# Group norm behind a scan: the four rows of squares added on GpSimd, and the first group's sum, power, spread and scaling inside the last scan step

## The chip, the cores and the metric

One core of one Trainium2 chip runs the kernel. The metric is device time in microseconds (us). The engines are TensorE (PE in the profile; its weight loads are PEld), VectorE (DVE), ScalarE (ACT), GpSimd (POOL) and SyncE (SP, which only issues DMAs here; ScalarE and GpSimd issue some too). Each engine works through its own queue in order and waits on semaphores.

## The reference

One layer of a hybrid encoder over 1024 prompt and 64 sample tokens (1088 together), 1024 channels. The part at issue is the end of branch B, after the chunked state-space scan:

```python
y = (y_diag + y_off) + d_skip[:, None] * xs            # the scan's output
y = y.reshape(b, L, D_INNER) * silu(z)                 # D_INNER = 2048
yg = y.reshape(b, L, N_SSM_GROUPS, D_INNER // N_SSM_GROUPS)      # 4 groups of 512 channels
yg = yg * lax.rsqrt(jnp.mean(yg * yg, axis=-1, keepdims=True) + EPS)
y = yg.reshape(b, L, D_INNER) * norm_w
b_out = y @ w_branch_b                                 # 2048 -> 1024
```

So per group and token 512 squares are summed, the sum becomes a reciprocal root, and the group is scaled with it before the projection. All arithmetic is fp32; matrix products are made as three passes over high and low parts (`w_hi`, `w_lo`, `act_a_hi`, `act_a_lo`), each part made by a ScalarE copy and a DVE subtraction.

## The kernel before

Activations lie with channels on the 128 partitions and tokens along the row, so a group of 512 channels is four tiles of 128 x 1088, and a sum over a group's channels goes over partitions and over four tiles.

**Scan.** For each of 4 groups there are 9 chunks (8 of 128 prompt tokens, one of 64 sample tokens). In a step (`ssd_step` on TensorE and DVE) TensorE makes the products of one chunk (`ssd_products`), the transposes of the next one (`ssd_tokens`, banks 3 and 4), and two sub-blocks of another matrix product (`third_of`, 24 matmuls each, banks 0 to 2), which fill its time. DVE makes the operands and carries the state (`yg` times `z_in`, state decay, `x_end`, `c_dec`, `mix`). GpSimd masks the decay with one select per chunk (`causal`, L658), ahead of the step. ScalarE makes the exponentials, and copies the finished banks to `gp`, stored to DRAM as `gp_s`. Finished `yg` tiles go to DRAM (`y_c`). The last scan step is group 3, chunk 8.

**Group norm of group g.** `y_again(g)` (SP) loads the group's four tiles into `y_in`. `group_norm(g, 0)` (ScalarE, L976) squares them into `ysq`. `group_sum(g)` (TensorE, L1483) adds over partitions and over the four tiles: for each of 9 chunks four matmuls with the squares as weights and a single column of ones, into column c of bank 3. The trace holds two records for each such fp32 matmul, 72 in all. `group_variance(g)` (DVE, L1986) scales the sums, `tokens_rms(g)` (GpSimd, L684) raises them to -0.5, `spread_rms(g)` (TensorE, L1500) spreads the tokens' factors over the partitions into banks 4 to 6, `y_norm(g, f)` (DVE, L1991) multiplies tile f with them, `group_norm(g, 2)` and `(g, 3)` (ScalarE, L982) copy the high parts, `y_low(g, f)` (DVE, L1998) subtracts for the low parts.

**Projection.** For each group four weight units (q = 0 to 3) of two pieces (m = 0, 1): piece 2q + m is three sub-blocks (banks 0 to 2; 368, 368 and 352 tokens) of 12 matmuls, made by `thirds` (L1264). DVE evacuates each bank into `acc` (L2064 for group 0, L2067 later, adding), and between the pieces does its other work in a fixed order: `w_lo` of the next unit (L1677), the pooling branch's `window_sums` (pieces 0 and 3; one to four additions of 1117 elements) and `means` (pieces 1 and 4), and for the next group `group_variance` (piece 2), `y_norm` and `y_low` (pieces 3 to 6). TensorE does `group_sum(g + 1)` after unit 0 and `spread_rms(g + 1)` after unit 1. ScalarE squares the next group during unit 0. GpSimd issues the pooling branch's loads and stores (`pool_in`, `pool_out`) and makes the powers.

The first group can hide behind nothing: all of its chain but the squares stands between the scan's end and the first projection matmul, which also waits for all four `y_low`.

Of the kernel before, what the change touches and what calls it, by code (L numbers as in the profile page):

```python
# [17 lines left out]
F32 = mybir.dt.float32  # L18
F32R = mybir.dt.float32r
ALU = mybir.AluOpType  # L20
# [3 lines left out]
P = 128  # L24
D = 1024
KT = D // P
SEQ, DEC = 1024, 64
# [21 lines left out]
def build(nc, A, O):  # L49
# [325 lines left out]
    with blk as block:  # L375
# [236 lines left out]
        def _(pool):  # L612
# [40 lines left out]
            def causal(g, j, k):  # L653

                pool.wait_ge(chunk_in[k], (g * 3 + j) * 64 + 64)
                pool.wait_ge(v_mix, g * NCH + j * 3 + k)
                pool.sem_inc(mask_turn, 1)
                pool.affine_select(out=decay[:, :, :], in_=acs_in[k][:, :, :], compare_op=ALU.is_ge, fill=-1e30, base=0,  # L658
                                   pattern=[[0, HPG], [1, CH]], channel_multiplier=-1).then_inc(masked, 1)

            def store_state(q, g):
                pool.wait_ge(edge_v, g * 2 + q + 1)
                pool.dma_start(ssm_out[q][g], state_out[q][:, :, :]).then_inc(edge_store[q], 16)

            for g in range(GROUPS):
                for k in range(3):
                    causal(g, 0, k)
                if g:
                    store_state(1, g - 1)
                    pool.wait_ge(edge_t, g * 3)  # L670
                pool.dma_start(state_in[:, :, :], ssm_in[g]).then_inc(st_in, 16)
                with pool.Fori(1, 3) as j:
                    for k in range(3):
                        causal(g, j, k)
                store_state(0, g)
            store_state(1, GROUPS - 1)

            def tokens_rms(g):
                if g:
# [5 lines left out]
                        .then_inc(rms_pow, 1)  # L685

            tokens_rms(0)

            pool.wait_ge(tails_v, 2)
            for q, k in enumerate((3, 6)):  # L690
# [10 lines left out]
            def pool_out(j):  # L701
                pool.wait_ge(pl_vec, PL_DONE[j])
                src = [pool_s0, pool_s1][(j // 2) % 2]
                pool.dma_start(gp_s[j][:, 0:SEQ], src[:, PW:PW + SEQ]).then_inc(pl_store, 16)
                pool.dma_start(gp_s[j][:, SEQ:T], src[:, at_s:at_s + DEC]).then_inc(pl_store, 16)
# [7 lines left out]
                pool.wait_ge(y_store[k], 12 * 16)  # L713
            pool_in(0)
            for g in range(GROUPS):
                pool_out(2 * g)
                pool_in(2 * g + 1)
                if g < GROUPS - 1:
                    tokens_rms(g + 1)
                pool_out(2 * g + 1)  # L720
                if g < GROUPS - 1:
                    pool_in(2 * g + 2)
# [531 lines left out]

        @block.tensor
        def _(pe):
            def thirds(ph, s0, steps):


                for n, (o, w) in enumerate(SUBS):  # L1260
                    wait_bank(ph, s0, n)
                    for k, (wt, at_) in enumerate(steps):
                        for q, (a, b) in enumerate(PASSES):
                            e = pe.matmul(PS[:, n, 0:w], wt[a], at_[b][:, o:o + w],  # L1264
                                          start=(k == 0 and q == 0), stop=(k == len(steps) - 1 and q == 2))
                    e.then_inc(mm[ph], 1)
                return e
# [176 lines left out]
            def state_turn(g, want):  # L1444
# [3 lines left out]
                    e = pe.transpose(PS[:, 7, f * P:(f + 1) * P], state[:, 2 * f:2 * f + 2, :], ident[:, :])  # L1448
                e.then_inc(edge_t, 1)

            def ssd_step(g, j, k, c, ahead):

                b = g * 3 + j
                ssd_products(g, j, k, c)
                if ahead:
                    ssd_tokens(*ahead)
                third_of(b, 2 * k)
                if c == NCH - 2:

                    state_turn(g, 9)  # L1460
                    pe.wait_ge(st_in, g * 16 + 16)
                    for f in range(4):
                        e = pe.transpose(PS[:, 5, f * P:(f + 1) * P], state_in[:, f, :], ident[:, :])
                    e.then_inc(edge_t, 1)
                if c == NCH - 1:
                    state_turn(g, 11)
                third_of(b, 2 * k + 1)

            def group(g, last):
# [8 lines left out]
                group(g, False)  # L1478
            group(GROUPS - 1, True)

            def group_sum(g):

                pe.wait_ge(ysq_ready, 4 * g + 4)  # L1483
                if g:
                    pe.wait_ge(rms_vec, 2 * g)
                for c in range(NCH):
                    L = CH if c < NCH - 1 else DEC
                    for f in range(4):
                        e = pe.matmul(PS[0:L, 3, c:c + 1], ysq[:, f, c * CH:c * CH + L], ones[:, 0:1],  # L1489
                                      start=(f == 0), stop=(f == 3))  # L1490
                e.then_inc(gs_mm, 1)

            def spread_rms(g):

                pe.wait_ge(rms_pow, 2 * g + 2)
                if g:
                    pe.wait_ge(yn_ready, 4 * g)
                for c in range(NCH):
                    L = CH if c < NCH - 1 else DEC
                    e = pe.matmul(PS[:, 4 + c // 4, (c % 4) * CH:(c % 4) * CH + L],  # L1500
                                  rms_g[0:L, c:c + 1].broadcast_to([L, P]), ident[0:L, 0:L], start=True, stop=True)
                e.then_inc(rms_wide, 1)

            group_sum(0)
            pe.wait_ge(yg_ready, NCH * GROUPS + 3)
            spread_rms(0)

            pe.wait_ge(edge_v, 2 * GROUPS)
            for q in range(2):
                e = pe.transpose(PS[0:3 * CT, 7, q * P:(q + 1) * P], conv_tail[:, q, :, :], ident[:, :])  # L1510
            e.then_inc(tails_t, 1)

            for g in range(GROUPS):
                pe.wait_ge(yb_lo, 4 * g + 4)
                for q in range(4):
                    v = q % 2
                    unit_ready(U_B + 4 * g + q)
                    for m in range(2):
                        thirds("brb", 24 * g + 6 * q + 3 * m,
                               [(cols(v, k, 256, m * P), tile_of(act_a, 4 * (g % 2) + k)) for k in range(4)])  # L1520
                    if q == 0 and g < GROUPS - 1:
                        group_sum(g + 1)
                    if q == 1 and g < GROUPS - 1:
                        spread_rms(g + 1)

# [148 lines left out]
        def _(dve):  # L1674
# [235 lines left out]
            def chunk_operands(g, j, k):  # L1910
# [11 lines left out]
                dve.tensor_tensor(mix[:, :, :], decay[:, :, :], PS[:, 4, P:2 * P].unsqueeze(1).broadcast_to([P, HPG, CH]),  # L1922
                                  ALU.mult).then_inc(v_mix, 1)

            def ssd_step(g, j, k, c, ahead):
                t = g * NCH + j * 3 + k
                dve.wait_ge(ssd_b, t + 1)
# [4 lines left out]
                e.then_inc(v_skip, 1)  # L1932
                dve.wait_ge(v_skip, t + 1)
                dve.tensor_tensor(yg[k][:, :, :], yg[k][:, :, :], z_in[k][:, :, :], ALU.mult).then_inc(yg_ready, 1)
                dve.wait_ge(state_ready, g * 11 + (j * 3 + k + 1 if c < 8 else 10))
                dve.tensor_tensor(state[:, :, :], state[:, :, :], head_col(bdec_tab, g, j, k), ALU.mult).then_inc(v_s0, 1)
                dve.wait_ge(v_s0, t + 1)
# [40 lines left out]
            group(GROUPS - 1, True)  # L1978


            def group_variance(g):
                if g:
                    dve.wait_ge(rms_pow, 2 * g)
                dve.wait_ge(gs_mm, g + 1)
                for r, c in [(P, slice(0, NCH - 1)), (DEC, slice(NCH - 1, NCH))]:
                    dve.tensor_scalar(rms_v[0:r, c], PS[0:r, 3, c], 1.0 / 512, EPS, ALU.mult, ALU.add).then_inc(rms_vec, 1)  # L1986

            def y_norm(g, f):
                v = g % 2
                dve.wait_ge(rms_wide, g + 1)  # L1990
                dve.scalar_tensor_tensor(y_in[v][:, f, :], y_in[v][:, f, :], cols_vec[:, 72 + 4 * g + f:73 + 4 * g + f],  # L1991
                                         PS[:, 4:7, :].rearrange("p b l -> p (b l)")[:, 0:T], ALU.mult, ALU.mult)\
                   .then_inc(yn_ready, 1)

            def y_low(g, f):
                v = g % 2
                dve.wait_ge(yb_hi, 4 * g + f + 1)
                dve.tensor_tensor(act_a[1][:, 4 * v + f, :], y_in[v][:, f, :],  # L1998
                                  act_a[0][:, 4 * v + f, :].bitcast(F32), ALU.subtract).then_inc(yb_lo, 1)

            dve.wait_ge(mm_free["ssd"], 75)
            dve.sem_inc(mm_free["brb"], 3)
            group_variance(0)
            for f in range(4):
                y_norm(0, f)
                if f:
                    y_low(0, f - 1)
            y_low(0, 3)
            for q in range(2):
                dve.wait_ge(edge_store[q], 16 * GROUPS)  # L2010
                dve.wait_ge(gp_store[q], 12 * 16)
# [43 lines left out]
            for g in range(GROUPS):  # L2055
                for q in range(4):
                    lo(U_B + 4 * g + q + 1, 1 - q % 2)
                    for m in range(2):
# [14 lines left out]
                            means(2 * g + piece // 4)  # L2073
                        if g < GROUPS - 1 and piece == 2:
                            group_variance(g + 1)
                        if g < GROUPS - 1 and 3 <= piece < 7:
                            y_norm(g + 1, piece - 3)
                        if g < GROUPS - 1 and 3 < piece < 7:
                            y_low(g + 1, piece - 4)
                        if g < GROUPS - 1 and piece == 6:  # L2080
                            y_low(g + 1, 3)


            dve.sem_inc(mm_free["pool"], 3)
# [351 lines left out]
```

## Time and profile before

| | us |
|---|---|
| median of the 3 runs shown | 2306.92 (2301.56 to 2308.63) |
| the profiled execution, its time | 2303.43 |
| its span in the trace | 2301.6 |
| TensorE busy in the span | 2175.6 (95%) |
| DVE busy | 1323.3 (57%) |
| ScalarE busy | 754.7 (33%) |
| GpSimd busy | 132.8 (6%) |

The mean granted TensorE clock of the profiled execution was 0.974 of full speed. Times in the rows below count from the start of the span. A busy TensorE is not one at its peak: its records stay busy at half clock and with a single column as well.

### The profile page before, as it was taken

How to read it: one execution, taken by the hardware profiler on the slowest of the kernel's cores; microseconds unless marked ns; L12 is line 12 of the kernel's file. 1: busy time of each engine (PE TensorE's matmuls, PEld its weight loads, DVE VectorE, ACT ScalarE, POOL GpSimd, SP SyncE). 2: the span in 40 equal slices, each digit the busy share in tenths (PEclk: the TensorE clock that was granted, in tenths of full speed). 3: DMA queues.
4: the chain of work that ended last, by engine and by line, in shares of the span. 5: the costliest groups of instructions: out<-in, count | busy, mean ns of one | idle time of the engine just before them, and what ended most of it. 6: DMA issues, size and time to landing. Idle time of an engine off the chain costs nothing.

```text
span 2301.6 us, 37609 instructions
## 1 busy us (share of the span) xinstructions
PE 2175.6 (95%) x14488; PEld 2095.1 (91%) x14488; DVE 1323.3 (57%) x2044; ACT 754.7 (33%) x1235; POOL 132.8 (6%) x185
## 2 busy tenths in 40 slices
PE   3999999997899999989999899999999999999997
PEld 2999999996899999979999798779999999999997
DVE  2677455554566666644557546556566666554554
ACT  4322222222444444421121424223323223234443
POOL 1000000000111111001010000000000000000110
PEclk9999999998899999988899999999999999999999
DMA  7556433333656666733232343434222221295663
GB/s 258 150 170 182 115 87 97 97 96 95 194 176 195 188 187 204 231 100 97 70 112 81 132 152 112 156 109 157 75 67 83 74 92 57 79 310 172 187 187 105
DMA packets 327513, 315.67 MB, mean 137 GB/s; under 512 B 15939, under 2 KB 284165, under 8 KB 326399
## 3 DMA queue, kind: packets, MB, share of 16 engines
q1 hardware_dynamic: 266144, 244.94, 34.7%
q10 hardware_dynamic: 53343, 41.84, 5.7%
q0 software_dynamic: 7936, 27.66, 3.2%
q8 instruction: 60, 0.98, 0.2%
q14 instruction: 30, 0.25, 0.0%
HBM read 235.47 MB, written 78.92 MB: 137 GB/s over the span
## 4 chain that ended last, share of the span: by engine, by line
PE 82%; issue 7%; DVE 6%; ACT 2%; DMA 2%; POOL 1%; ACTq 0%; SPq 0%; DVEq 0%; POOLq 0%
PE PS L1264 27%; PE PS L1611 18%; PE PS L1440 12%; PE PS L1649 9%; PE PS L1556 3%; PE PS L1428 3%; PE PS L1489 2%; PE PS L1421 1%; PE PS L1349 1%; PE PS L1409 1%; DVE ada_sum L1734 1%; DMA x<-h_s 1%; DMA bc_head<-in_d_skip 1%; PE PS L1500 0%; DVE pool_s L2038 0%
## 5 line engine op out<-in xcount | busy, mean ns | idle before, releaser
L1264 PE MATMUL PS<-act_a_hi,w_hi 128*128 128x368 f32 (+1 forms) x1296 | 430.2, 332 | 14.4 <-DVE act_a_lo L1998 9.6
L1264 PE MATMUL PS<-act_a_hi,w_lo 128*128 128x368 f32 (+1 forms) x1296 | 427.5, 330 | 0.0
L1264 PE MATMUL PS<-act_a_lo,w_hi 128*128 128x368 f32 (+1 forms) x1296 | 427.2, 330 | 0.0
L1677 DVE TENSOR_TENSOR w_lo<-w_raw,w_hi 128x1024 fp32r<-128x1024 f32 x94 | 120.4, 1280 | 267.9 <-ACT w_hi L773 267.6
L1264 PEld LDWEIGHTS PS<-act_a_hi,w_hi 128*128 128x128 f32 x1296 | 246.6, 190 | 20.0 <-DVE act_a_lo L1998 10.0
L1264 PEld LDWEIGHTS PS<-act_a_lo,w_hi 128*128 128x128 f32 x1296 | 246.6, 190 | 0.0
L1264 PEld LDWEIGHTS PS<-act_a_hi,w_lo 128*128 128x128 f32 x1296 | 246.4, 190 | 0.0
L1440 PE MATMUL PS<-act_a_hi,w_hi 128*128 128x368 f32 (+1 forms) x576 | 192.5, 334 | 0.0
L1440 PE MATMUL PS<-act_a_lo,w_hi 128*128 128x368 f32 (+1 forms) x576 | 188.9, 328 | 0.0
L1440 PE MATMUL PS<-act_a_hi,w_lo 128*128 128x368 f32 (+1 forms) x576 | 188.6, 327 | 0.0
L1611 PE MATMUL PS<-act_b_hi,blk_hi 128*128 128x272 f32 x640 | 184.3, 288 | 3.2 <-DVE g_val L2189 3.2
L1611 PE MATMUL PS<-act_b_hi,blk_lo 128*128 128x272 f32 x640 | 184.7, 289 | 0.0
L1611 PE MATMUL PS<-act_b_lo,blk_hi 128*128 128x272 f32 x640 | 184.4, 288 | 0.0
L773 ACT ACTIVATE w_hi<-w_raw 128x1024 fp32r<-128x1024 f32 x94 | 99.5, 1059 | 253.4 <-PE PS L1264 207.4
L1649 PE MATMUL PS<-f_b,w_hi 128*128 128x384 f32 (+1 forms) x576 | 140.1, 326 | 3.0 <-DVE w_lo L2322 3.0
L1611 PE MATMUL PS<-t_hi,blk_hi 128*128 128x272 f32 x480 | 138.2, 288 | 0.0
L1611 PE MATMUL PS<-t_hi,blk_lo 128*128 128x272 f32 x480 | 138.2, 288 | 0.0
L1611 PE MATMUL PS<-t_lo,blk_hi 128*128 128x272 f32 x480 | 138.1, 288 | 0.0
L1611 PEld LDWEIGHTS PS<-act_b_hi,blk_hi 128*128 128x128 f32 x640 | 120.6, 189 | 3.5 <-issue 3.5
L1611 PEld LDWEIGHTS PS<-act_b_lo,blk_hi 128*128 128x128 f32 x640 | 120.5, 188 | 0.0
L1611 PEld LDWEIGHTS PS<-act_b_hi,blk_lo 128*128 128x128 f32 x640 | 120.4, 188 | 0.0
L1649 PE MATMUL PS<-f_a,w_hi 128*128 128x384 f32 (+1 forms) x480 | 117.9, 329 | 0.6 <-DVE w_lo L2322 0.6
(310 smaller groups left out, 4509.4 us busy)
## 6 DMA issues: line engine op xcount, KB each, us to landing
w_raw<-in_w_in SPq DMA_DIRECT2D x64, 512.0 KB, 4.9
acs_in<-acs_c SPq DMA_DIRECT2D x36, 512.0 KB, 5.7
w_raw<-in_w_ffn_down SPq DMA_DIRECT2D x34, 512.0 KB, 4.1
ada<-in_w_ada SPq DMA_DIRECT2D x16, 1024.0 KB, 5.7
d_raw<-in_w_ffn_down SPq DMA_DIRECT2D x32, 512.0 KB, 4.2
gp_s<-gp ACTq DMA_DIRECT2D x24, 544.0 KB, 4.5
f_s<-g_val POOLq DMA_DIRECT2D x22, 544.0 KB, 3.6
pair_raw<-in_w_ffn_gate SPq DMA_DIRECT2D x10, 1024.0 KB, 6.8
```

Source lines behind the costliest of these rows:

```text
L773: act.activation(w_split[v][0][:, :], w_raw[v][:, :], ACT.Copy).then_inc(hi_ready, 1)
L1264: e = pe.matmul(PS[:, n, 0:w], wt[a], at_[b][:, o:o + w], start=(k == 0 and q == 0), stop=(k == len(steps) - 1 and q == 2))
L1349: e = pe.matmul(PS[:, b, 0:w], w_split[v][a][:, k * P:(k + 1) * P], act_a[c][:, k, o:o + w], start=(k == 0 and p_ == 0), stop=(k == KT - 1 ...
L1409: pe.transpose(PS[:, 3, f * P:(f + 1) * P], xs_in[k][:, f, :], ident[:, :])
L1421: pe.matmul(PS[:, 7, :], b_tok[:, :], x_end[:, :, :], start=True, stop=True)
L1428: e = pe.matmul(PS[q * HD:(q + 1) * HD, 6, f * CH:(f + 1) * CH], lhs[:, h, :], rhs[:, h, :], start=first, stop=not first)
L1440: e = pe.matmul(PS[:, n, 0:w], w_split[v][a][:, k * P:(k + 1) * P], act_a[c][:, k, o:o + w], start=(k == 0 and p_ == 0), stop=(k == KT - 1 ...
L1489: e = pe.matmul(PS[0:L, 3, c:c + 1], ysq[:, f, c * CH:c * CH + L], ones[:, 0:1], start=(f == 0), stop=(f == 3))
L1556: e = pe.matmul(PS[0:L, 2 * (t % 2) + h, :], act_b[b][:, k, t * CH:t * CH + L], wo_res[k // 4][a][:, k % 4, h * 512:(h + 1) * 512], start= ...
L1611: e = pe.matmul(PS[:, b + s, 0:HT // 2], w_block[j][a][:, k, :], MOVING[j][c][s][:, k, :], start=(k == 0 and q == 0), stop=(k == 3 and q = ...
L1649: e = pe.matmul(PS[:, 4 * h + m, 0:w], w_split[v][a][:, k * 512 + m * P:k * 512 + (m + 1) * P], f_tiles(c, 2 * j + k, 1, w).rearrange("p o ...
L1677: dve.tensor_tensor(w_split[v][1][:, :], w_raw[v][:, :], w_split[v][0][:, :].bitcast(F32), ALU.subtract)\
```

## The change

GpSimd adds the four tiles of squares to one, in two additions (two tiles onto two, then one onto one). `group_sum` then needs 9 matmuls in place of 36. For group 0 GpSimd adds behind its last select of the scan, and in the last scan step TensorE does `group_sum(0)` where the transposes of a next chunk would stand, and `spread_rms(0)` between the step's two other sub-blocks; DVE does `group_variance(0)` between the output product and the state decay of that step, and the four `y_norm(0, f)` right behind it. The projection of group 0 waits for one `y_low` at a time. GpSimd's store of the last state moves behind `tokens_rms(0)`. In the projection GpSimd adds for group g + 1 at the head of group g, ahead of `pool_out(2g)`; `group_sum(g + 1)` moves behind piece 2; three `y_norm` stand at piece 4, one and two `y_low` at piece 5, two `y_low` at piece 6.

```diff
@@ gpsimd
+            def square_sums(g):
+                for q, (n, after) in enumerate(((2, 4), (1, 5))):
+                    pool.wait_ge(ysq_ready, 6 * g + after)
+                    pool.tensor_tensor(ysq[:, 0:n, :], ysq[:, 0:n, :], ysq[:, n:2 * n, :], ALU.add).then_inc(ysq_ready, 1)
...
                 with pool.Fori(1, 3) as j:
                     for k in range(3):
                         causal(g, j, k)
+                if g == GROUPS - 1:
+                    square_sums(0)
                 store_state(0, g)
-            store_state(1, GROUPS - 1)
...
             tokens_rms(0)
+            store_state(1, GROUPS - 1)
...
             for g in range(GROUPS):
+                if g < GROUPS - 1:
+                    square_sums(g + 1)
                 pool_out(2 * g)
@@ tensor
-            def thirds(ph, s0, steps):
+            def thirds(ph, s0, steps, ready=None):
...
                     for k, (wt, at_) in enumerate(steps):
+                        if n == 0 and ready is not None:
+                            pe.wait_ge(yb_lo, ready + k + 1)
...
             def group_sum(g):
-                pe.wait_ge(ysq_ready, 4 * g + 4)
+                pe.wait_ge(ysq_ready, 6 * g + 6)
...
-                    for f in range(4):
-                        e = pe.matmul(PS[0:L, 3, c:c + 1], ysq[:, f, c * CH:c * CH + L], ones[:, 0:1],
-                                      start=(f == 0), stop=(f == 3))
+                    e = pe.matmul(PS[0:L, 3, c:c + 1], ysq[:, 0, c * CH:c * CH + L], ones[:, 0:1], start=True, stop=True)
...
             def ssd_step(g, j, k, c, ahead):
                 ssd_products(g, j, k, c)
                 if ahead:
                     ssd_tokens(*ahead)
+                else:
+                    group_sum(0)
                 third_of(b, 2 * k)
...
+                if not ahead:
+                    pe.wait_ge(yg_ready, NCH * GROUPS + 3)
+                    spread_rms(0)
                 third_of(b, 2 * k + 1)
...
-            group_sum(0)
-            pe.wait_ge(yg_ready, NCH * GROUPS + 3)
-            spread_rms(0)
...
             for g in range(GROUPS):
-                pe.wait_ge(yb_lo, 4 * g + 4)
...
                         thirds("brb", 24 * g + 6 * q + 3 * m,
-                               [(cols(v, k, 256, m * P), tile_of(act_a, 4 * (g % 2) + k)) for k in range(4)])
-                    if q == 0 and g < GROUPS - 1:
-                        group_sum(g + 1)
+                               [(cols(v, k, 256, m * P), tile_of(act_a, 4 * (g % 2) + k)) for k in range(4)],
+                               4 * g if q == m == 0 else None)
+                        if q == 1 and m == 0 and g < GROUPS - 1:
+                            group_sum(g + 1)
@@ vector
                 dve.tensor_tensor(yg[k][:, :, :], yg[k][:, :, :], z_in[k][:, :, :], ALU.mult).then_inc(yg_ready, 1)
+                if not ahead:
+                    group_variance(0)
...
+            for f in range(4):
+                y_norm(0, f)
             dve.wait_ge(mm_free["ssd"], 75)
             dve.sem_inc(mm_free["brb"], 3)
-            group_variance(0)
             for f in range(4):
-                y_norm(0, f)
-                if f:
-                    y_low(0, f - 1)
-            y_low(0, 3)
+                y_low(0, f)
...
-                        if g < GROUPS - 1 and 3 <= piece < 7:
-                            y_norm(g + 1, piece - 3)
-                        if g < GROUPS - 1 and 3 < piece < 7:
-                            y_low(g + 1, piece - 4)
-                        if g < GROUPS - 1 and piece == 6:
-                            y_low(g + 1, 3)
+                        if g < GROUPS - 1 and 4 <= piece < 6:
+                            for f in ((0, 1, 2), (3,))[piece - 4]:
+                                y_norm(g + 1, f)
+                        if g < GROUPS - 1 and 5 <= piece < 7:
+                            for f in ((0, 1), (2, 3))[piece - 5]:
+                                y_low(g + 1, f)
```

## Rows read from the trace of the kernel before

**Rows 1.** Busy time by stretch: us, busy PE, PEld, DVE, ACT, POOL, PEclk, DMA
```profile
1056.00:1057.00 1.00, 1.00 (x11) 1.00 (x11) 1.00 (x1) 0.00 (x0) 0.85 (x2) 1.00 0.00 0
1058.00:1059.00 1.00, 1.00 (x6) 1.00 (x7) 0.00 (x0) 0.00 (x0) 0.31 (x1) 0.50 0.74 258
1101.00:1164.00 63.00, 63.00 (x375) 62.78 (x374) 35.55 (x57) 11.86 (x12) 6.61 (x10) 0.89 0.35 105
```

**Rows 2.** Chain in order of time, scan's end to projection: start, us, what
```profile
1000.77 0.86 PE PS L1421 x2
...
1012.01 10.15 PE PS L1489 x72
...
1022.49 2.20 POOL rms_g L684 x2
...
1024.83 4.38 PE PS L1500 x18
...
1029.24 2.61 DVE y_in L1991 x2
...
1039.36 10.74 PE PS L1264 x51
```

**Rows 3.** Chain in order of time, groups 0 to 2 and pool stage
```profile
1053.52 10.64 PE PS L1489 x72
1064.15 13.71 PE PS L1264 x72
...
1115.81 11.41 PE PS L1489 x72
1127.22 14.52 PE PS L1264 x72
...
1143.88 35.80 PE PS L1264 x216
1179.68 10.52 PE PS L1489 x72
1190.20 13.82 PE PS L1264 x72
...
1286.72 7.51 PE PS L1264 x36
```

**Rows 4.** Timeline of TensorE, third sub-block of the projection
```profile
1045.52 0.32 PE L1264 MATMUL PS<-act_a_hi,w_hi 128*128 128x352 f32 x1
```

**Rows 5.** Timeline of ScalarE at the scan's end, ScalarE and DVE in group 1
```profile
1012.54 0.35 ACTq L966 DMA_DIRECT2D gp_s<-gp  x1
...
1105.00 4.10 ACT L976 ACTIVATE ysq<-y_in 128x1088 f32<-128x1088 f32 x4
...
1110.98 1.32 DVE L2038 TENSOR_TENSOR pool_s<-pool_x 128x1117 f32<-128x1117 f32 x1
```

**Rows 6.** Groups by line, GpSimd: busy us, mean ns, idle before
```profile
L756 POOL TENSOR_TENSOR fx<-fx,final_w 128x1024 f32<-128x1024 f32 x6 | 14.4, 2406 | 19.0 <-ACT fx L1232 19.0
```

**Rows 7.** Timeline of GpSimd and DVE at two selects of the scan
```profile
690.26 0.68 DVE L1950 COPY state_out<-PS 128x512 f32<-128x512 f32 x1
...
690.55 1.09 POOL L658 TENSOR_SCALAR_AFFINE_SELECT decay<-acs_in 128x1024 f32<-128x1024 f32 x1 [9.48 <-DVE mix L1922]
...
961.49 1.10 POOL L658 TENSOR_SCALAR_AFFINE_SELECT decay<-acs_in 128x1024 f32<-128x1024 f32 x1 [9.66 <-DVE mix L1922]
...
961.54 2.12 DVE L1677 TENSOR_TENSOR w_lo<-w_raw,w_hi 128x1024 fp32r<-128x1024 f32 x1 [0.28 <-ACT w_hi L773]
```

**Rows 8.** Timeline of GpSimd and DVE before the last scan step
```profile
989.28 1.09 POOL L658 TENSOR_SCALAR_AFFINE_SELECT decay<-acs_in 128x1024 f32<-128x1024 f32 x1 [15.04 <-DVE mix L1922]
...
992.37 0.69 DVE L1934 TENSOR_TENSOR yg<-yg,z_in 128x512 f32<-128x512 f32 x1
...
998.57 0.68 DVE L1946 COPY state<-PS 128x512 f32<-128x512 f32 x1
```

**Rows 9.** Timeline of SP's queue, last load of y_again(1)
```profile
1019.52 1.74 SPq L438 DMA_DIRECT2D y_in<-y_c  x1
```

**Rows 10.** Page part 6, DMA issues: KB each, median us to landing
```profile
y_in<-y_c SPq DMA_DIRECT2D x16, 512.0 KB, 7.0
```

More of the change, by code:

```diff
@@ L1449, in state_turn, with group_sum, spread_rms @@
                 e.then_inc(edge_t, 1)
+            def group_sum(g):
+                pe.wait_ge(ysq_ready, 6 * g + 6)
+                if g:
+                    pe.wait_ge(rms_vec, 2 * g)
+                for c in range(NCH):
+                    L = CH if c < NCH - 1 else DEC
+                    e = pe.matmul(PS[0:L, 3, c:c + 1], ysq[:, 0, c * CH:c * CH + L], ones[:, 0:1], start=True, stop=True)
+                e.then_inc(gs_mm, 1)
+            def spread_rms(g):
+                pe.wait_ge(rms_pow, 2 * g + 2)
+                if g:
+                    pe.wait_ge(yn_ready, 4 * g)
+                for c in range(NCH):
+                    L = CH if c < NCH - 1 else DEC
+                    e = pe.matmul(PS[:, 4 + c // 4, (c % 4) * CH:(c % 4) * CH + L],
+                                  rms_g[0:L, c:c + 1].broadcast_to([L, P]), ident[0:L, 0:L], start=True, stop=True)
+                e.then_inc(rms_wide, 1)
             def ssd_step(g, j, k, c, ahead):
@@ L1479, in _ @@
             group(GROUPS - 1, True)
-            def group_sum(g):
-                pe.wait_ge(ysq_ready, 4 * g + 4)
[L1484 to L1487, printed above, removed]
-                    for f in range(4):
-                        e = pe.matmul(PS[0:L, 3, c:c + 1], ysq[:, f, c * CH:c * CH + L], ones[:, 0:1],
-                                      start=(f == 0), stop=(f == 3))
[L1491 to L1502, printed above, removed]
-            group_sum(0)
-            pe.wait_ge(yg_ready, NCH * GROUPS + 3)
-            spread_rms(0)
             pe.wait_ge(edge_v, 2 * GROUPS)
@@ L1923, in chunk_operands, with group_variance, y_norm, y_low @@
                                   ALU.mult).then_inc(v_mix, 1)
+            def group_variance(g):
+                if g:
+                    dve.wait_ge(rms_pow, 2 * g)
+                dve.wait_ge(gs_mm, g + 1)
+                for r, c in [(P, slice(0, NCH - 1)), (DEC, slice(NCH - 1, NCH))]:
+                    dve.tensor_scalar(rms_v[0:r, c], PS[0:r, 3, c], 1.0 / 512, EPS, ALU.mult, ALU.add).then_inc(rms_vec, 1)
+            def y_norm(g, f):
+                v = g % 2
+                dve.wait_ge(rms_wide, g + 1)
+                dve.scalar_tensor_tensor(y_in[v][:, f, :], y_in[v][:, f, :], cols_vec[:, 72 + 4 * g + f:73 + 4 * g + f],
+                                         PS[:, 4:7, :].rearrange("p b l -> p (b l)")[:, 0:T], ALU.mult, ALU.mult)\
+                   .then_inc(yn_ready, 1)
+            def y_low(g, f):
+                v = g % 2
+                dve.wait_ge(yb_hi, 4 * g + f + 1)
+                dve.tensor_tensor(act_a[1][:, 4 * v + f, :], y_in[v][:, f, :],
+                                  act_a[0][:, 4 * v + f, :].bitcast(F32), ALU.subtract).then_inc(yb_lo, 1)
             def ssd_step(g, j, k, c, ahead):
@@ L1978, in _ @@
             group(GROUPS - 1, True)
[L1981 to L1999, printed above, removed]
+            for f in range(4):
+                y_norm(0, f)
             dve.wait_ge(mm_free["ssd"], 75)
             dve.sem_inc(mm_free["brb"], 3)
-            group_variance(0)
             for f in range(4):
-                y_norm(0, f)
-                if f:
-                    y_low(0, f - 1)
-            y_low(0, 3)
+                y_low(0, f)
             for q in range(2):
```

## Prediction

> **What bounds the kernel now.** I read the page first. Its chain of waits names TensorE for most of the span, so what counts is time that TensorE spends on the touched work, waits for it, or loses in clock. The busy time by stretch, read next, gives TensorE 63.00 of 63.00 us in the second group of the branch projection [rows 1]: there every TensorE microsecond removed is worth one, until another engine is late. Then I read the chain in order of time: first around the end of the scan [rows 2], where TensorE does the 72 records of `group_sum(0)` (10.15 us), DVE and GpSimd make the power, TensorE spreads it, and DVE and ScalarE make the operands until the projection starts at 1039.36; then through the projection [rows 3], where each later `group_sum` stands as a block of 10.5 to 11.4 us. In the 1 us windows the clock is 1.00 while the tiny matmuls begin, and 0.50 two microseconds on (11 records in the one, 6 in the other) [rows 1]: the low of the two levels, 1.2 instead of 2.4 GHz. It outlasts the sum: the next 72 projection matmuls take 13.71, 14.52 and 13.82 us, where 72 of an even stretch take 35.80 / 3 = 11.93 [rows 3].
>
> **The three later sums.** Removed: 10.64 + 11.41 + 10.52 = 32.57 us of sums and 1.78 + 2.59 + 1.89 = 6.26 us of slow clock behind them, 38.8 us. In their place stand 9 matmuls, 18 records, at 11 records per us [rows 1], 1.64 us each, 4.9 in all. I cost their clock at nothing, as it was still full while the first of the old records ran [rows 1]; if it falls after all, 1.8 to 2.6 us come back each time. Saved: 33.9 us.
>
> **The first group.** Call the scan's end E = 1012.0. Before, the third sub-block of the projection starts at 1045.52 [rows 4] at full clock, where a sub-block of 12 matmuls takes 12 x 0.166 = 1.99 us; so the first would end, at that pace, at E + 31.5. After, the last scan step also holds the sum (1.64) and the spread, 4.38 us at half clock [rows 2], so 2.2 at full: the scan ends at E' = E + 3.85. The variance and power run under the sub-block between them (24 matmuls, 4.0 us); the power is 2.20 [rows 2], the variance a tenth of that, so they are hidden; uncovered they would cost some 2.5 us. The four `y_norm` (2.61 us for two, 5.2 in all [rows 2]) run under the last sub-block and the ScalarE work behind it; uncovered they would cost about 1.5. Behind it ScalarE copies the last bank and issues its store, done 0.9 us after the scan's end before (1012.54 + 0.35 [rows 5]), and makes the first high part (1.1, an estimate from one square, 4.10 / 4 [rows 5]). Four `y_low` follow, taken at the 1.3 of a `y_norm` of the same size, and, as TensorE now waits tile by tile, three matmuls (0.5): 0.9 + 1.1 + 5.2 + 0.5 = 7.7. So the first sub-block ends at E' + 7.7 = E + 11.55, a gain of 19.95. TensorE idles or starves for about 7 us there; behind a stop in the pool stage that follows, 36 matmuls took 7.51 us instead of 5.97 [rows 3]. I take 1.5 off: 18.45 us. Moved store: `store_state(1, 3)` now waits behind the power on GpSimd's queue, about 2 us later than before, but the next loads into that space wait anyway for the last `gp_s` store, which leaves after the scan's end; it costs nothing unless it lands after that store.
>
> Gain before any new wait: 33.9 + 18.45 = 52.35 us.
>
> **What is added: GpSimd's adds.** The nearest row is GpSimd's product of two 128x1024 tiles, 2.41 us [rows 6]. By element, the 2176 and 1088 elements cost 5.1 and 2.55, 7.7 us per group. What matters is whom they hold up. A DVE sum of 1117 elements with two SBUF inputs takes 1.32 us [rows 5], so a `w_lo` of 1024 should take 1.21. One that starts just after a 1.10 us select of GpSimd takes 2.12 [rows 7]: it ends 1.1 us after the select does, so it stood still until then. A copy out of PSUM under another select took 0.68 [rows 7], as it does alone [rows 8]. So DVE work with two SBUF inputs waits out a streaming GpSimd instruction, and everything queued behind it on DVE waits as well.
>
> The Trainium skill ("SBUF — State Buffer", section "Who interferes with whom") says the same of the shared port pair: an exclusive lock, held for a whole instruction by whoever issues first. The trace agrees on the blocking, with the 2.12 us; who gets the pair when both wait is what the next prices turn on, and no row of before shows it.
>
> *In the scan.* The last select runs 989.28 to 990.37 [rows 8]; the first add follows, to 995.5. DVE's product with `z` (992.37, two SBUF inputs) stands still 3.1 us, and the state update behind it. The copy of the new state (998.57 + 0.68) had 1.5 us to spare before the next products at 1000.77 [rows 2, 8]. So at least 1.6 us are lost; if the second add also gets in front of the state decay, 3.1 + 2.55 - 1.5 = 4.1. I take 3.5, nearer to the upper end, because the second add also stands before `x_end` if it misses the decay.
>
> *Group 1 of the projection.* The squares end at 1105.00 + 4.10 = 1109.1, so the first add holds the pair to 1114.2; the window sums, two SBUF inputs, started at 1110.98 [rows 5]: 3.2 us late. They come before the evacuation of piece 1's banks: 1110.98 + 2 x 1.36 + 0.55 + 3.2 = 1117.5, and TensorE wants a bank back at 1115.8 [rows 3]: it waits 1.7 us, or 4.25 if the second add comes between the two sums. Take 3.0. *Group 2* has one window sum more (1.36): 3.05 to 5.6, take 4.3.
>
> *Group 0* has another limit. `y_again(1)` can only load when the scan's space is free: its last load is issued at 1021.26 [rows 9], E + 9.3, and a load takes a median of 7.0 us [rows 10]: landing at E' + 16.3, squares E' + 20.4, adds E' + 28.1. TensorE reaches its `group_sum` after nine sub-blocks: E' + 7.7 + 1.5 + 8 x 1.99 = E' + 25.1. It waits 3.0; between 0.5 (data there earlier) and 6 (the pool load in the way, or a `w_lo` between the adds). Take 3.5.
>
> *DVE's new order.* In piece 4 three `y_norm` (3.9) stand together where a `y_norm` and a `y_low` (2.6) stood, 1.3 us longer without an evacuation; no TensorE wait was there before [rows 1]. Between 0 and 1.3 in each of three groups; take 2.6 together.
>
> New waits: 3.5 + 3.0 + 4.3 + 3.5 + 2.6 = 16.9. These stops may drop the clock like the one in the pool stage; two of them at 1.5: 3.0 (0 to 6). Net 52.35 - 19.9 = 32.4 us. With every low end the waits are 6.85 and the net 45.5; with every upper end (4.1 + 4.25 + 5.6 + 6 + 3.9 + 6 = 29.85) it is 22.5.
>
> **Rivals.** (a) *The adds hold nobody*: the window sums and the scan go on. For it: that copy of 0.68 us; against it the 2.12 us. Waits left 3.0 + 2.6, net 46.75: 2256.7 us. (b) *GpSimd's second add wins every race*: it waits already while the DVE instruction runs. Waits 4.1 + 4.25 + 5.6 + 3.5 + 2.6 and three clock losses 4.5, net 27.8: 2275.6 us. By the skill's rule of the first issuer (same page and section) this is how it would go. (c) *TensorE waits inside the last scan step*, for the power or the adds, so that the first group gives about 10 us less: 2281 us. Against it: the adds start at 990.4, so they are over about 998, and the sum comes at the earliest behind the products that begin at 1000.77. (d) *Slower than before: the adds take far longer beside a busy DVE than the 2.41 us row says*, as DVE takes the pair between their parts. Each microsecond of a pair of adds is paid in four places; 32.4 / 4 = 8.1 us more, a pair of 15.8 us or twice the row's rate, eats everything. At 20 us a pair the time is 2303.4 + 4 x 12.3 - 32.4 = 2320 us. For it: no row shows a long add under DVE load; against it, the select held DVE up and not the other way round [rows 7].
>
> **How the numbers follow.** Chances: my forecast 0.56, (a) 0.13, (b) 0.20, (c) 0.06, (d) 0.05. The profiled execution took 2303.43 us; less 32.4 it is 2271.0, and that I predict. The median of the runs shown, 2306.92, stands 3.5 higher, so 2274.5 is just as near. Range: the upper ends give 2281, the low ends and (a) 2256 to 2258; with the 3.5 us and some more for (c), 2256 to 2285. Within 0.3% means within 6.9 us, about what a measurement tells from no change: that needs 25 us of the gain lost, half of (d) at most: 0.03; slower 0.03; faster 0.94.
>
> **What the new profile would show.** Right: 18 records per `group_sum` at 1.6 to 1.8 us, clock 1.00 through them; the projection starting 13 to 17 us earlier; GpSimd adds of 5.1 and 2.6 us, with DVE's two-SBUF rows stretched beside them; TensorE stops for `acc` in piece 2 of groups 1 and 2, and for the adds in group 0. Wrong: adds much above 5.1, or a TensorE stop of more than 6 us at any of these places; a clock of 0.50 behind the short sums; the DVE rows not stretched at all; or a first gap that stays near 27 us.

## Result and the profile after the change

The changed kernel takes 2287.87 us (median of 4 runs, 2287.1 to 2289.09), the kernel before 2307.11 us (2301.56 to 2308.63): ratio 0.9918, 95% interval 0.9899 to 0.9937. It is faster, by 19.2 us where 32.4 were forecast, and the time lies 2.9 us above the range. The profiled execution took 2287.81 us, its span 2286.2 us, the granted clock 0.976 on average.

Between the last select of the scan (989.28 before [rows 8], 987.50 after) and the first projection of the pool stage (1286.72 before [rows 3], 1268.28 after) the time went from 297.44 to 280.78 us: 16.7 us come from the changed stretch. The 1.78 us by which the select comes earlier lie ahead of it, in code that is the same. The chain of waits, in order of time, first through the last scan step and group 0 (start, us, what):

```profile
999.43 4.91 PE PS L1452 x24
...
1007.10 2.08 PE PS L1470 x18
1009.18 4.24 PE PS L1452 x24
...
1013.86 2.15 PE PS L1480 x18
...
1040.58 4.89 POOL ysq L669
...
1045.54 3.54 POOL ysq L669
...
1049.12 3.88 PE PS L1470 x18
```

Sum and spread of the first group (2.08 and 2.15 us) now stand inside the last step, with 24 matmuls of 4.24 us between them that cover variance and power, as forecast. In group 0 GpSimd's two adds are on the chain: TensorE waits for them, and then does the 18 records in 3.88 us. The same view through groups 1 and 2:

```profile
1094.25 3.78 DVE pool_x L2042
1098.27 2.38 DVE pool_tail L2044
...
1104.07 7.56 PE PS L1276 x36
1111.63 1.89 PE PS L1470 x18
1113.51 7.68 PE PS L1276 x36
...
1166.13 8.82 PE PS L1276 x36
1174.95 1.89 PE PS L1470 x18
1176.83 6.14 PE PS L1276 x36
...
1268.28 8.96 PE PS L1276 x36
```

A block of 36 matmuls takes 6.14 us at full clock (the last but one row); here it takes 7.56, 7.68 and 8.82. TensorE's timeline has the stops ahead of them in brackets (start, us, engine, line, operation, idle time before and what ended it):

```profile
997.64 0.73 PE L1460 MATMUL PS<-ident,state 128*128 128x128 f32 x3 [3.53 <-DVE state L1971]
...
1049.12 1.01 PE L1470 MATMUL PS<-ones,ysq 128*128 128x1 f32 x4 [3.27 <-POOL ysq L669]
...
1075.60 0.41 PE L1276 MATMUL PS<-act_a_hi,w_hi 128*128 128x368 f32 x1 [0.92 <-DVE acc L2075]
...
1104.07 0.64 PE L1276 MATMUL PS<-act_a_hi,w_hi 128*128 128x368 f32 x1 [4.36 <-DVE acc L2078]
...
1166.13 0.64 PE L1276 MATMUL PS<-act_a_hi,w_hi 128*128 128x368 f32 x1 [5.70 <-DVE acc L2078]
```

The wait at 1075.60 is behind VectorE's three `y_norm` of piece 4; groups 1 and 2 have one like it each (0.93 and 0.91 us). Why VectorE is late is seen in its timeline beside GpSimd's, in the scan and in group 1:

```profile
988.55 7.76 POOL L669 TENSOR_TENSOR ysq<-ysq 128x2176 f32<-128x2176 f32 x2
...
990.58 3.38 DVE L1965 TENSOR_TENSOR yg<-yg,z_in 128x512 f32<-128x512 f32 x1
993.89 2.97 DVE L1969 TENSOR_TENSOR state<-state,bdec_tab 128x512 f32<-128x512 f32 x1
...
1093.09 7.50 POOL L669 TENSOR_TENSOR ysq<-ysq 128x2176 f32<-128x2176 f32 x2 [19.48 <-ACT ysq L986]
...
1093.80 0.52 DVE L2078 TENSOR_TENSOR acc<-PS,acc 128x352 f32<-128x352 f32 x1 [1.36 <-PE PS L1276]
1094.25 3.77 DVE L2042 COPY pool_x<-cols_pool 128x15 f32<-128x15 f32 x1
1098.05 0.18 DVE L2043 COPY pool_tail<-pool_x 128x15 f32<-128x15 f32 x1
1098.27 2.37 DVE L2044 COPY pool_tail<-pool_x 128x15 f32<-128x15 f32 x1
```

The product with `z` took 0.69 us before [rows 8] and takes 3.38; the state decay behind it takes 2.97. In group 1 two copies of 15 elements, 0.16 to 0.18 us when they are free, take 3.77 and 2.37: each ends within 0.05 us of the end of one of GpSimd's two adds (1097.98 and 1100.60). The accumulation at 1093.80, with one operand in PSUM, runs under the add in 0.52 us, as it does elsewhere. And the granted clock, by stretch of group 1 (us; busy PE, PEld, DVE, ACT, POOL; PEclk; DMA):

```profile
1104.00:1107.00 3.00, 2.93 (x10) 2.96 (x11) 2.86 (x7) 0.00 (x0) 0.12 (x1) 0.50 0.00 0
1107.00:1111.00 4.00, 4.00 (x26) 4.00 (x25) 1.84 (x3) 0.00 (x0) 2.06 (x4) 0.99 0.63 191
1111.00:1114.00 3.00, 3.00 (x25) 2.97 (x25) 0.75 (x3) 0.00 (x0) 0.01 (x1) 0.99 0.79 295
1114.00:1117.00 3.00, 3.00 (x12) 3.00 (x11) 0.00 (x0) 0.00 (x0) 2.18 (x2) 0.50 0.00 0
```

It is at the low level (1.2 GHz) behind the stop, back at 2.4 GHz, and at 1.2 GHz again behind the sum of 1.89 us (1111.63). The sum itself runs at full clock, as the forecast said; that it costs nothing afterwards is wrong.

### The profile page after: what moved, and what is told of

Its sections match the earlier page's. It is cut to its first block, busy times and chain, and to the rows that moved or that the text cites. A ratio compares the mean times of both kernels' runs of the same rounds, so it can differ in the third digit from the quotient of the medians.

```text
span 2286.2 us, 37185 instructions
## 1 busy us (share of the span) xinstructions
PE 2152.0 (94%) x14272; PEld 2068.5 (90%) x14272; DVE 1346.3 (59%) x2044; ACT 753.9 (33%) x1235; POOL 163.7 (7%) x193
## 4 chain that ended last, share of the span: by engine, by line
PE 79%; issue 7%; DVE 7%; ACT 2%; DMA 2%; POOL 1%; ACTq 0%; SPq 0%; DVEq 0%; POOLq 0%
PE PS L1276 26%; PE PS L1622 18%; PE PS L1452 12%; PE PS L1660 9%; PE PS L1567 3%; PE PS L1440 3%; PE PS L1433 1%; PE PS L1361 1%; PE PS L1594 1%; PE PS L1421 1%; DVE pool_s L2049 1%; DVE ada_sum L1745 1%; DMA x<-h_s 1%; DMA bc_head<-in_d_skip 1%; PE PS L1470 0%
```

## Experiments

All times are medians. The kernel before, on the same chips, took 2307.11 us beside the changed kernel, 2308.19 beside e1 to e4, 2306.18 beside e6, e7, e8 and e10, and 2305.91 beside the second e6, e9 and e11; so a difference between kernels of two comparisons is uncertain by 1 to 2 us besides the spread of each. Two theories stood against each other. **Lock:** GpSimd's adds hold up VectorE, and TensorE's next work waits for VectorE. **Late result:** the adds cost because the sum waits for them.

**e1: the adds left out.**

```
-  for q, (n, after) in enumerate(((2, 4), (1, 5))):
-      pool.wait_ge(ysq_ready, 6 * g + after)
-      pool.tensor_tensor(ysq[:, 0:n, :], ...).then_inc(ysq_ready, 1)
+  pool.wait_ge(ysq_ready, 6 * g + 4)
+  pool.sem_inc(ysq_ready, 2)
```

> The changed kernel without GpSimd's additions: group_sum sums only the first tile of squares, so the norm is taken over 128 of 512 channels. Lock theory (DVE work with two SBUF inputs, and SBUF copies, stands still while an add runs; TensorE runs out of banks and then runs at half clock): about 29 us below the changed kernel's 2287.9, near 2259, with no TensorE stop at the end of the scan or in piece 2 of groups 1 and 2. Rival 'moved order' (the three y_norm in a row and the later group_sum cost the time): within 3 us of 2288. Rival 'late result' (only the wait for the sum in group 0 counts): about 2281.

Measured: 2264.62 us, ratio 0.9806 (0.9789 to 0.9824). The adds cost 23.3 us in all (2287.9 - 2264.6). The stop in the scan and those of 3.27, 4.36 and 5.70 us are gone; the three of 0.9 at piece 4 stay, so they aren't the adds' doing (e4 below takes them out by VectorE's order alone). And the clock still falls behind each short sum, with no stop ahead of it (the chain; the 36 matmuls behind the other two sums took 7.66 and 7.67):

```profile
1041.87 1.89 PE PS L1469 x18
1043.75 7.67 PE PS L1275 x36
```

**e8: the adds run, and TensorE doesn't wait for them.** They write other rows; the sum reads the first tile only. ScalarE's next squares still wait for the adds.

```
-  pool.wait_ge(ysq_ready, 6 * g + after)
-  pool.tensor_tensor(ysq[:, 0:n, :], ysq[:, 0:n, :], ysq[:, n:2 * n, :], ALU.add)...
+  pool.tensor_tensor(ysq[:, 2:2 + n, :], ysq[:, 2:2 + n, :], ysq[:, src:src + n, :], ALU.add)...
...
-  pe.wait_ge(ysq_ready, 6 * g + 6)
+  pe.wait_ge(ysq_ready, 4 * g + 4)
```

> Left out: the sum reads only the first tile of squares. GpSimd makes the same two adds at the same place, into other rows, and TensorE doesn't wait for them. Theory (the adds hold VectorE's small copies and products, which TensorE's next work needs): the stop in the scan (3.5), those of groups 1 and 2 (4.4 and 5.7) stay, only the wait for the adds themselves in group 0 (3.3, and the slow clock behind it) goes: 2287.9 - 4 to 6 = 2282 to 2284. Rival (the adds cost because their result is late): as with the adds left out, 2264.6.

Measured: 2284.45 us, ratio 0.9908 (0.9891 to 0.9924), 19.8 us above e1. VectorE's timeline in the scan and in group 1:

```profile
992.62 2.97 DVE L1973 TENSOR_TENSOR state<-state,bdec_tab 128x512 f32<-128x512 f32 x1
...
1093.78 3.77 DVE L2046 COPY pool_x<-cols_pool 128x15 f32<-128x15 f32 x1
```

TensorE's stops are 3.36 in the scan, 4.36 and 5.70 in groups 1 and 2. In group 0 the wait for the adds is gone, but two waits for VectorE's evacuations stand there (0.79 and 3.05), because its pool work is held instead. A late result explains at most the 3.4 us by which e8 lies below the changed kernel, and the intervals of the two ratios overlap; the other 19.8 of the 23.3 us stay although TensorE doesn't wait for the adds, and that is what the lock says.

**e3: the same adds in eight parts of 136 columns.**

```
-  pool.tensor_tensor(ysq[:, 0:n, :], ysq[:, 0:n, :], ysq[:, n:2 * n, :], ALU.add).then_inc(ysq_ready, 1)
+  for o in range(0, T, 136):
+      e = pool.tensor_tensor(ysq[:, 0:n, o:o + 136], ysq[:, 0:n, o:o + 136], ysq[:, n:2 * n, o:o + 136], ALU.add)
+  e.then_inc(ysq_ready, 1)
```

> GpSimd's additions in eight column parts each (0.65 and 0.32 us). Lock theory with the pair given up between instructions: a DVE instruction waits for one part at a time, the scan and groups 1 and 2 lose less, about 2276. If GpSimd keeps the pair from part to part: no change, 2288. Rival 'late result': 2288 or slightly more, as the total of the adds is the same.

Measured: 2273.96 us, ratio 0.9849 (0.9832 to 0.9866), 13.9 us below the changed kernel with the same arithmetic. GpSimd's and VectorE's timelines in group 1:

```profile
1093.63 13.60 POOL L670 TENSOR_TENSOR ysq<-ysq 128x272 f32<-128x272 f32 x16 [19.45 <-ACT ysq L988]
...
1094.80 0.36 DVE L2044 COPY pool_x<-cols_pool 128x15 f32<-128x15 f32 x1
...
1096.66 1.84 DVE L2051 TENSOR_TENSOR pool_s<-pool_x 128x1117 f32<-128x1117 f32 x1
```

Now VectorE gets in between the parts: the copy takes 0.36 instead of 3.77, the window sum 1.84 instead of 1.32, and GpSimd pays, 13.60 instead of 7.50 us for the pair. The stop in the scan is gone; those in groups 1 and 2 fall to 0.78 and 2.58. In group 0 the wait for the adds grows from 3.27 to 6.41: where the result is late, slower adds make it later. GpSimd's loads and stores, which stand behind the adds on its queue, are not the cause of the stops in groups 1 and 2: here they stand behind 6.1 us more of adds, and the stops are shorter.

**e2 (the second to be run): the adds on VectorE**, in the scan behind its last `w_lo`, in the projection at the head of unit 1, behind the `w_lo` that stands there.

```
-  square_sums(g + 1)          # GpSimd
...
   lo(U_B + 4 * g + q + 1, 1 - q % 2)
+  if q == 1 and g < GROUPS - 1:
+      square_sums(g + 1)      # VectorE
```

> The same two additions on DVE in place of GpSimd: for group 0 behind the last w_lo of the scan, later at the head of unit 1. 3.6 us of DVE per group. Lock theory: near 2263, 25 us below the changed kernel, with about 1 us of TensorE waits per group in place of 3 to 6. Rival 'moved order': 2288 or more. Rival 'DVE is too full': the adds only move the waits, 2280 to 2290.

Measured: 2274.36 us, ratio 0.9854 (0.983 to 0.9877). VectorE does the pair in 2.35 + 1.30 = 3.65 us. TensorE waits 0.38 in the scan and 1.38, 1.38 and 1.34 for the adds, and 0.92 to 0.93 at each piece 4. That is 13.5 us below the changed kernel where the lock theory gave 25 and about 1 us of waits per group; it lies between the theory and both rivals.

**e4: only the order of the scaling.**

```
-  for f in ((0, 1, 2), (3,))[piece - 4]:     # y_norm
+  for f in ((0, 1), (2, 3))[piece - 4]:
...
-  for f in ((0, 1), (2, 3))[piece - 5]:      # y_low
+  for f in ((0,), (1, 2, 3))[piece - 5]:
```

> The changed kernel with two y_norm at piece 4, two at piece 5 and one y_low there, three y_low at piece 6. Lock theory: only the three waits of 0.9 us behind piece 4 go, 2285. Rival 'moved order': 10 us or more, below 2278.

Measured: 2284.82 us, ratio 0.9892 (0.9873 to 0.991), 3.1 us below the changed kernel, which is within the two intervals. The trace has what the expectation named: the three waits at piece 4 are gone, the others stay (4.37, 5.71, and 5.20 instead of 3.27 for the adds in group 0).

**e10: the move without the adds.** The sums have 72 records again, at the changed kernel's places, and its order of the scaling.

```
-  for q, (n, after) in enumerate(((2, 4), (1, 5))):      # the body of square_sums
...
+  pass
...
-  pe.wait_ge(ysq_ready, 6 * g + 6)
+  pe.wait_ge(ysq_ready, 4 * g + 4)
...
-  e = pe.matmul(PS[0:L, 3, c:c + 1], ysq[:, 0, ...], ones[:, 0:1], start=True, stop=True)
+  for f in range(4):
+      e = pe.matmul(PS[0:L, 3, c:c + 1], ysq[:, f, ...], ones[:, 0:1], start=(f == 0), stop=(f == 3))
```

> No adds; the sums of 72 records as before, but at the places of the changed kernel, and its order of the scaling. It parts the move from the adds. From the kernel without adds: each sum 10.9 instead of 1.9 us, so 2264.6 + 4 x 9.0 = 2300.6, and the clock behind each sum is as slow as behind the short one. So the move alone is worth some 7.5 us against the kernel before. Rival (the sums of 72 keep the clock low longer than the short ones do, at the new places as at the old): 2304 or more. Rival (a long sum gives VectorE and ScalarE time to catch up, so the waits of 0.9 us at piece 4 go too): 2298.

Measured: 2309.2 us (10 runs), ratio 1.001 (0.9996 to 1.0024): the move alone gives nothing. The first rival held. The chain:

```profile
1000.75 12.15 PE PS L1469 x72
1012.91 6.18 PE PS L1450 x24
...
1031.55 19.95 PE PS L1274 x102
1051.50 11.38 PE PS L1469 x72
1062.87 8.63 PE PS L1274 x36
```

The projection reaches its steady run at 1031.55 instead of 1039.36 [rows 2], 7.8 us earlier; 3.0 of these lie ahead of the last two scan steps, in code that is the same (their products begin at 986.24 against 989.21). Groups 0 to 2 give the other 4.8 back, and more: from there to piece 2 of group 3 (1242.49 against 1243.39) TensorE needs 210.9 instead of 204.0 us. The three later sums take 11.38, 11.64 and 12.07 instead of 10.64, 11.41 and 10.52 [rows 3], 2.5 more; the waits at piece 4 are 2.7; the 72 matmuls behind each sum take 1.3 more in all. So the change gains by its shorter sums alone: they are worth 2309.2 - 2264.6 = 44.6 us at the new places (e10 against e1), the adds that make them possible cost 23.3, and 21.3 are left.

**e6: VectorE's adds ahead of the operand copy, and e4's order**, run twice.

```
+  if q == 1 and g < GROUPS - 1:
+      square_sums(g + 1)      # VectorE
   lo(U_B + 4 * g + q + 1, 1 - q % 2)
```

> The adds run on VectorE (as in the second experiment), now ahead of the projection's next operand copy, and the operands of the next group are scaled two and two at pieces 4 and 5 and rounded one and three at pieces 5 and 6. Theory (the GpSimd adds keep VectorE from its memory, and the moved order of the scaling costs three waits of 0.9 us at piece 4): the three waits of 1.38 us and the three of 0.92 us go, 2274.4 - 4.1 - 2.8 = about 2267.5. Rival (the waits at VectorE's adds only move to the next evacuation, since VectorE has the same work): 2274.4 - 2.8 = 2271.6.

> The kernel with VectorE's adds and the new order once more, beside the cut one on the same chip: 2261.4 as before, if its gain over the changed kernel (26.5 us, where 20.4 was expected) is no accident of a few runs.

Measured: 2261.36 us, ratio 0.9806 (0.9786 to 0.9825), and beside the last kernels 2257.91 (2256.76 to 2259.66), ratio 0.9793 (0.9778 to 0.9808). It beats the kernel before and the changed one, and is as fast as e1, which does no adds but has the waits at piece 4 (0.9806 both). TensorE's waits for the adds are 0.58 in the scan and 0.18 to 0.26 in the groups, and piece 4 has none. By its profiled execution it gains 8.7 us on e2 (2271.64, 2262.95), and 6.0 of these are the waits taken out (7.3 in e2, 1.3 here). But 3.4 us of the 8.7 lie ahead of the last two scan steps, in code that is the same, so within the changed stretch other things took some of the 6.0 back. The place of the adds and the order were changed together; no run parts them.

**e7 and e11: the later sums cut up**, in e6's kernel: in three parts of 6 records between sub-blocks (e7), in parts of 10 and 8 (e11). `group_variance` follows one sub-block later. Between the two only where the parts go differs:

```
-  if q == 1 and m == 0 and g < GROUPS - 1:
-      group_sum(g + 1)
+  # thirds(..., behind): after sub-block n the part behind[n] of the sum
+  e7:   {0: (g + 1, 2)} if m else {1: (g + 1, 0), 2: (g + 1, 1)}
+  e11:  {0: (g + 1, 1)} if m else {2: (g + 1, 0)}
```

> As the kernel with VectorE's adds and the new order, but each later sum of 18 single-column records is cut into three of six, each put between sub-blocks of the projection; the scaling's first step follows one sub-block later. Theory (the half clock behind a sum follows from one unbroken run of 1.9 us in which TensorE moves single columns): the next 36 matmuls take 6.14 us instead of 7.6 in each group, so 4 to 5 us less than its sister, about 2263. Rival (the chip answers to any single-column records, or to their number): the falls come in other places, the same time as the sister or up to 4 us more. Rival (the later first step of the scaling makes the spread late): a wait ahead of the spread takes back what the clock gives.

> VectorE's adds and the new order, with each later sum in two parts (ten records behind the third sub-block of piece 2, eight behind the first of piece 3), so that the first part stands where the whole sum stood and the adds are needed no earlier. In the cut in three the 48 matmuls among and behind the parts took 8.26 us, 172 ns each, against 7.68 for 36 (213 ns) behind the whole sum, but TensorE waited 2.1 us instead of 0.26 for the adds. Theory (one unbroken sum brings the half clock): 3 x 1.5 = 4.5 us below the uncut kernel, about 2257. Rival (a part of ten records is already enough to bring it): the same as the uncut kernel, 2261, or above.

Measured: e7 2265.44 us, ratio 0.983 (0.981 to 0.985), 4.1 above e6 in the same comparison; e11 2265.79 us, ratio 0.9823 (0.9808 to 0.9838), 7.9 above e6. In e7 the clock holds; the busy time by stretch around the first later sum, in e7 (columns as above):

```profile
1042.00:1044.00 2.00, 2.00 (x17) 2.00 (x16) 0.64 (x2) 0.00 (x0) 0.00 (x0) 1.00 0.78 257
1044.00:1046.00 2.00, 2.00 (x16) 1.99 (x15) 0.31 (x1) 0.00 (x0) 0.00 (x0) 1.00 0.05 13
```

The same view of the same stretches in the second run of e6, where the clock falls to the low level behind the whole sum:

```profile
1042.00:1044.00 2.00, 2.00 (x13) 1.97 (x13) 0.84 (x4) 0.00 (x0) 1.00 (x1) 0.85 0.72 224
1044.00:1046.00 2.00, 2.00 (x8) 2.00 (x7) 0.37 (x1) 0.00 (x0) 1.18 (x2) 0.50 0.15 47
```

The 1.5 us per group are there, but the first part stands a sub-block earlier, and the wait for VectorE's adds grows from 0.26 to about 2.15 us: a loss of 1.9 against a gain of 1.5. That accounts for about 1 of the 4.1 us. In the two profiles 1.6 more are 108 matmuls of group 3, the same in both kernels, at 19.64 against 18.07 us (more on these below). e11 avoids the wait, and its clock holds in groups 0 and 2 (24 matmuls in 4.12 us) and falls in group 1 (6.12). From the projection's start to the pool stage it needs 224.0 us in its profile, e6 223.8; the other 7.7 us of the two spans lie in unchanged code ahead of and behind that stretch, 2.8 of them in the 24 matmuls behind the scan's sum, which the cut doesn't touch. Why the uncut kernel loses less clock there stays open. So the sum cut in three kept its clock, but neither cut made the kernel faster, and both expectations of a gain missed.

**e9: e3's parts with e4's order.**

> GpSimd's adds in parts of 136 columns, and the new order of the scaling. The order was worth 3.1 us to the changed kernel and (with the adds ahead of the operand copy, in one) 13.0 to VectorE's adds. Theory (the order takes only the three waits of 0.92 us at piece 4): 2274.0 - 2.8 = 2271.2. Rival (with adds that leave VectorE gaps the old order was what kept the later waits of 2.6 and 0.8 us alive too): 2268 or less.

Measured: 2275.96 us, ratio 0.9868 (0.985 to 0.9885). No gain over e3. The waits at piece 4 are gone (2.7 us), but in the two profiles three of the six blocks of 36 beside the later sums are slower, by 0.7, 1.6 and 1.4 us (group 1, behind the sum: 7.68 against 6.13). By these profiles the clock took back what the order gave.

## Why the prediction was too low

**Right: the adds and the lock.** The adds take 4.9 and 2.5 to 2.8 us (5.1 and 2.55 forecast; 3.5 once, in group 0); the projection starts 15.8 us earlier, 14.0 counted from the last select (13 to 17); variance, power and the first scaling are covered. e8 and e3 show the cause that was forecast: VectorE stands still while a GpSimd instruction streams. The Trainium skill ("SBUF — State Buffer", section "Who interferes with whom") has the pair as a lock held for a whole instruction by the first issuer; the trace agrees, with 3.38 us for a product of 0.69, and with e3, where parts let VectorE in.

**Mis-sized: the new waits (16.9 us).** They measure 19.6: 3.53 in the scan (3.5 forecast), 3.27 in group 0 (3.5), 4.36 in group 1 (3.0), 5.70 in group 2 (4.3) and 2.76 behind the three `y_norm` (2.6). In groups 1 and 2 both adds stood in front of VectorE's work, so these places went to their upper ends (4.25, 5.6); the scan's 3.5 was a pick between 1.6 and 4.1, and that it came out is partly luck. Rival (b), in which the second add always goes first, was the better forecast of the waits (20.05 in all), but with three clock losses of 1.5 it is still 12 us too low. The instructions that are held were not the window sums, as the prediction had it, but the 15-element copies ahead of them.

**The step that failed: the clock, "I cost their clock at nothing" for the sums and "two of them at 1.5: 3.0" for the stops.** Against 6.14 us for 36 matmuls, 1.89 for a sum and the rows of before for the last scan step, 10.7 us of slow clock stand in the changed kernel's trace. 9.2 of these are behind stops, four of them instead of two: 1.8 in the scan (the products of the last step begin 5.35 us later behind the select than before, 1004.34 against 1000.77, and only 3.53 of that is the stop), 2.0 + 1.3 in group 0 (the sum itself and the 36 matmuls behind it), 1.4 in group 1 and 2.7 in group 2. The other 1.5 are behind the sum of group 1. e1 shows what the sums cost where no stop is near: 1.5 us behind each of the later three and 1.8 in the scan, 6.3 in all. The same run tests the step by itself: without the waits for the adds the prediction's terms give 52.35 - 2.6 = 49.75 us, and e1 gains 43.6 (2308.19 - 2264.62); the 6.2 us that are missing are about what the clock takes. The prediction read full clock in the first microsecond of the old sum [rows 1] and took that for the whole of the new one and what follows; the clock fell after the sum.

Waits (2.7) and clock (7.7) make 10.4 of the 15.7 us by which the stretch falls short of the forecast (32.4 - 16.7). The 18 records take 1.89 to 2.08 instead of 1.64 us, 1.2 more. 108 matmuls of group 3 took 19.54 us where they took 18.07 in before, 1.5 more; ten of the thirteen profiles have 19.5 to 19.7 there and three (before, e6, e8) 18.1, so this can't be put down to the change. Some 2.6 us are not attributed.

**The other rivals.** (a) adds that hold nobody: ruled out by e8. (c) a wait inside the last step for the power or the adds: there is none. (d) adds stretched under VectorE's load: whole adds took at most 4.89 + 3.54 us, but adds in parts took 13.6, near that rival's break-even pair of 15.8, and the kernel was still 34 us faster than the one before, since what they then hold up is small.

## What to carry to other kernels

Where GpSimd takes work from a TensorE chain, price not its own duration but the whole queue of small VectorE instructions between two SBUF tiles that stand behind it; if VectorE can do the same work in 3.65 us, as here, putting it there beats offloading it (2274 against 2288 us, and 2258 to 2261 at a point with slack and with the better order). If it must be GpSimd, cut the instruction in parts so that VectorE gets in between. And a sum of thin matmuls can have a price behind it, in the clock, even when it has become short, and so has every stop: read the first full-size matmuls after it before costing it at nothing.

## What the runs showed of the hardware

- A VectorE copy of 128x15 elements between SBUF tiles was held for 3.77 us by a GpSimd add, though it has one input. The Trainium skill ("SBUF — State Buffer", "Who interferes with whom") says that such copies can run in a mode that takes the shared pair; the trace agrees, with 0.18 us for the copy that comes as the first add has ended. An accumulation with one operand in PSUM took its usual 0.52 us under the same add.
- GpSimd's two adds and VectorE's two instructions took turns in the scan: first add, VectorE's product, second add, VectorE's decay (988.55 to 996.87).
- Eight parts instead of one instruction stretched GpSimd's pair from 7.50 to 13.60 us under VectorE's load, and VectorE's window sum only from 1.32 to 1.84.
- The clock behind a short sum isn't fixed by the code: in two profiles of e6 the 36 matmuls behind the third of the later sums took 7.67 and 6.14 us, and the 24 behind the scan's sum 5.54 and 4.26. The same holds behind a stop: 108 matmuls of group 3, behind a wait of 2.3 us in both, took 18.07 us in the one, with the granted clock 1.00, and 19.63 in the other, with 0.89 in the 4 us from 1220. The chain of the first run of e6:

```profile
1153.04 7.67 PE PS L1272 x36
...
1220.51 18.07 PE PS L1272 x108
```

and of the second:

```profile
1150.93 6.14 PE PS L1272 x36
...
1216.88 19.63 PE PS L1272 x108
```
